# A hybrid layer with expert retrieval on one core: the stages behind the mixers, once for all 520 tokens or in two token groups

## The diff under test

All token-wise stages behind the mixers take a group of tiles: EARLY (tiles 0 and 1) or LATE (tiles 2, 3 and the samples). Both mixers with their sample parts still run for all tokens first. Then the gates, branches, w_out, second norm and queries run for EARLY; beside those queries the first 16 steps of the gather loop run. Then the same stages run for LATE, and in each a number of gather steps (`STEPS_BESIDE`, 232 in all) is woven into the programs of GpSimd, TensorE, ScalarE and VectorE; the other three engines do theirs five steps behind GpSimd. What is left of the loop follows in `finish`. A step is one `peer_u` gather, from step 48 on with the `peer_v` gathers that `wanted` gives: one per step up to step 256. The branch and query weights and w_out are loaded, rounded and split once for each group. Branches now go in strips of 128 columns, the products of gate A's columns moved to the second projection, scores are kept in SBUF, and the retention states of the samples are loaded in their own stage.

```diff
+STEPS_BESIDE = {"open": 16, "gate_a": 16, "gate_b": 26, "branches": 56, "w_out": 33, "norm2": 15, "queries": 86}
...
+class Group:
+    def __init__(self, *tiles):
+        self.tiles, self.rows = tiles, [ROWS[t] for t in tiles]
+        self.at, self.n = tiles[0] * P, sum(ROWS[t] for t in tiles)
+        self.span = slice(self.at, self.at + self.n)
+        self.chunks = sum(r == P for r in self.rows)
+        self.prompt = self.chunks * P
+        self.samples = NS in self.rows
+        self.name = "ab"[int(self.samples)]
...
+EARLY, LATE = Group(0, 1), Group(2, 3, 4)
...
+def staggered(rows, beside, *stages):
+    last = len(rows) + len(stages) - 1
+    for s in range(last):
         for n, stage in enumerate(stages):
-            if 0 <= s - n < NT:
-                stage(s - n, ROWS[s - n])
+            if 0 <= s - n < len(rows):
+                stage(s - n, rows[s - n])
+        beside((s + 1) / last)
...
-def retention_prompt(k, a, o, qk_b, v_b, kb_tok, S_sample):
+def retention_prompt(k, a, o, qk_b, v_b, kb_tok):
...
-                sp.dma_start(S_sample[:, :, :, :].rearrange("p b h v -> p (b h) v"),
-                             a["state_ret"][0].rearrange("b h k v -> k (b h) v")).then_inc(loaded, 16)
-                sp.wait_ge(loaded, 16)
                 sp.wait_ge(s_done, NCH)
...
-def retention_sample(k, a, o, qk_b, v_b, S):
+def retention_sample(k, a, o, g, qk, v_b, S, bg=Idle()):
...
+                sp.dma_start(S[:, :, :, :].rearrange("p b h v -> p (b h) v"),
+                             a["state_ret"][0].rearrange("b h k v -> k (b h) v")).then_inc(loaded, 16)
...
-def gate_and_turn(k, a, name, o_tok, gate, gn, width, hi, lo):
+def gate_and_turn(k, a, name, g_, o_tok, gate, gn, width, hi, lo, extra=(), bg=Idle()):
...
-                for t, r in enumerate(ROWS):
+                for t, r in enumerate(rows):
+                    bg.pool(pool, 0.5 * t / NTG)
                     pool.tensor_tensor(heads(gate, t, r), heads(gate, t, r),
                                        g[0:r, :].unsqueeze(1).to_broadcast([r, H, width]), ALU.mult).then_inc(gained, 1)
                     if t == 0:
                         side.on_gpsimd(pool)
+                bg.pool(pool)
...
+def branches(k, a, g, oa, ob, sel_dram, hi, lo, bg=Idle()):
...
+        tiles = [(br, c) for br in range(2) for c in range(DC)]
+        weights, inner, chunks = (a["w_br_a"][0], a["w_br_b"][0]), (oa, ob), (H, DC)
...
+            def _(sp):
+                for n, (br, c) in enumerate(tiles):
+                    wait(sp, split, n - 1)
+                    sp.dma_start(raw[n % 2][:, 0:chunks[br], :], columns(weights[br], c * P, P)).then_inc(loaded[n % 2], 16)
+                    if n < 2:
+                        sp.dma_start(sel[n][:, :, :], sel_dram[:, n * DC:(n + 1) * DC, g.span]).then_inc(sel_loaded[n], 16)
+            @block.gpsimd
+            def _(pool):
+                bg.pool(pool)
...
+                for n in range(len(tiles) + 1):
+                    if n < len(tiles):
+                        lower(n)
+                    if n:
+                        merge(n - 1)
+                    if n > DC + 1:
+                        lower_x(n - 2 - DC)
+                    bg.dve(dve, n / len(tiles))
...
+            def _(pe):
+                for n, (br, c) in enumerate(tiles):
+                    pe.wait_ge(split, n + 1)
+                    wait(pe, taken, n - 3)
+                    x_hi, x_lo = inner[br]
+                    mm3(pe, k.pb[n % 4][:, 0:g.n], chunks[br], lambda x, i: x[:, i, :], w_hi[n % 2], w_lo[n % 2],
+                        lambda x, i: x[:, i, :], x_hi, x_lo).then_inc(products, 1)
+                    bg.pe(pe, (n + 1) / len(tiles))
...
+def w_out(k, a, g, hi, lo, x_tok, h_tok, bg=Idle()):
...
+                for n in range(steps):
+                    wait(sp, split, n - 1)
+                    sp.dma_start(raw[n % 2][:, :, :], columns(a["w_out"][0], n * WCOLS, WCOLS)).then_inc(loaded[n % 2], 16)
+                    if n == 0:
+                        for t, r in enumerate(g.rows):
+                            x = a["x_prompt"][0, g.tiles[t] * P:(g.tiles[t] + 1) * P, :] if r == P else a["x_sample"][:, 0, :]
+                            sp.dma_start(x_tok[0:r, t, :], x).then_inc(x_loaded, 16)
...
+                def add(n):
+                    cols = slice(n * WCOLS, (n + 1) * WCOLS)
+                    for t, r in enumerate(g.rows):
+                        q = n * count + t
+                        dve.wait_ge(products, q + 1)
+                        dve.tensor_tensor(h_tok[0:r, t, cols], x_tok[0:r, t, cols], k.pb[q % 4][0:r, 0:WCOLS],
+                                          ALU.add).then_inc(taken, 1)
+                        bg.dve(dve, (q + 1) / (steps * count))
...
+def queries(k, a, g, hi, lo, w_raw, keys_in, ex, bg):
...
+                for n in range(2, HP):
+                    sp.wait_ge(split, n - 1)
+                    sp.dma_start(w_raw[n % 2][:, :, :], columns(a["peer_wq"][0], n * P, P)).then_inc(loaded[n % 2], 16)
...
+                for n in range(HP):
+                    lower(n)
+                    if g.samples:
+                        bg.dve(dve, (n + 1) / HP)
+                    elif n in (3, 5):
+                        ex.open(dve, n // 2 - 1)
+                    elif n > 5:
+                        bg.dve(dve, (n - 5) / (HP - 6))
...
+                for n in range(HP):
+                    pe.wait_ge(split, n + 1)
+                    wait(pe, q_done, n - 1)
+                    mm3(pe, k.pb[2 + n % 2][:, 0:g.n], DC, lambda x, c: x[:, c, :], w_hi[n % 2], w_lo[n % 2],
+                        lambda x, c: x[:, c, :], hi, lo).then_inc(products, 1)
+                    if n % 2 == 0 and n:
+                        score(n // 2 - 1)
+                    bg.pe(pe, (n + 1) / HP)
...
+    HELD = 2 * PH
     START, LAG = 3 * TOPK, 3 * TOPK // 2
...
+    HALFWAY, V_HALFWAY = 2 * HK, 13 * TOPK
+    SAMPLES_AT = 24
+    LATER = 3
+    STEPS = SLOTS + LAG
+    BEHIND = {"pool": 0, "dve": 5, "act": 5, "pe": 5}
...
+    def wanted(self, n):
+        if n < self.START:
+            return 0
+        if n < self.HALFWAY:
+            return (n + 1 - self.START) * self.V_HALFWAY // (self.HALFWAY - self.START)
+        if n < self.SLOTS:
+            left = self.SLOTS - self.LAG - self.V_HALFWAY
+            return self.V_HALFWAY + (n + 1 - self.HALFWAY) * left // (self.SLOTS - self.HALFWAY)
+        return n + 1 - self.LAG
+    def allot(self, steps):
+        self.start, self.end = self.end, self.end + steps
+        return self
+    def until(self, engine, part):
+        stop = min(self.STEPS, max(0, self.start + int((self.end - self.start) * part) - self.BEHIND[engine]))
+        first, self.done[engine] = self.done[engine], max(self.done[engine], stop)
+        return range(first, self.done[engine])
...
+    def pool(self, pool, part=1.0):
+        for n in self.until("pool", part):
+            u, i = divmod(n, TOPK)
+            if n < self.SLOTS:
+                if i == 0 and u < self.SAMPLE:
+                    pool.wait_ge(self.idx_ready, self.place[u] + 1)
+                if i == 0 and u == self.SAMPLE:
+                    pool.wait_ge(self.sample_in, 32)
+                wait(pool, self.dotted, n - RING + 1)
+                pool.indirect_dma_start(self.u_row[:, n % RING, :], None, self.a["peer_u"][0],
+                                        bass.IndirectOffsetOnAxis(ap=self.index_of(n), axis=0)).then_inc(self.u_loaded[n % RING], 16)
+            for m in self.downs[n]:
+                wait(pool, self.v_done, m - RING + 1)
+                pool.indirect_dma_start(self.v_row[:, m % RING, :], None, self.a["peer_v"][0],
+                                        bass.IndirectOffsetOnAxis(ap=self.index_of(m), axis=0)).then_inc(self.v_loaded[m % RING], 16)
...
+    def dve(self, dve, part=1.0, also=None):
+        for n in self.until("dve", part):
+            u, i = divmod(n, TOPK)
+            if n < self.SLOTS:
+                self.dot(dve, n)
+            here = self.after.get(u, ())
+            if here and i % (4 // len(here)) == 1:
+                turn = i // (4 // len(here))
+                self.retrieve(dve, here[turn // 4], turn % 4)
+            if i == 4 + self.LATER and 1 <= u <= self.SAMPLE + 1:
+                self.weigh(dve, u - 1)
...
+        def feed_forward(g, hi, lo, ex=None):
+            count = len(g.rows)
+            allot = lambda name: ex.allot(STEPS_BESIDE[name]) if g.samples else idle
+            with ExitStack() as c:
+                w_raw = [k.sb(f"wq_raw{b}_{g.name}", [P, DC, P], F32, c) for b in range(2)]
+                with ExitStack() as c2:
+                    h_tok = k.sb("h_tok_" + g.name, [P, count, D], F32, c2)
+                    with ExitStack() as c3:
+                        w_out(k, a, g, hi, lo, k.sb("x_again_" + g.name, [P, count, D], F32, c3), h_tok, allot("w_out"))
+                    if g.samples:
```

(129 more changed lines are left out.)

938 lines of the change are left out of this document (496 added, 442 removed).

## The computation

```python
def trunk(x, conv_buf, s_delta, s_ret, pos, layer_w, norm_final):
    h = x                                       # D_MODEL = 1024
    m, c_new, sd_new, sr_new = token_mixers(rmsnorm(h, norm_mix), ...)
    h = h + m
    f = peer(rmsnorm(h, norm_ffn), peer_wq, peer_keys, peer_u, peer_v)
    h = h + f
    return rmsnorm(h, norm_final), c_new, sd_new, sr_new

def token_mixers(xn, ...):
    proj = xn @ w_in                            # q, k, v, gates of two mixers, sel_a, sel_b
    o_a, s_delta_new = gated_delta(conv_silu(qkv_a), ...)     # 4 heads, 128 x 128 state
    o_b, s_ret_new = retention(rope(q_b), rope(k_b), v_b, s_ret)   # 4 heads, 128 x 256 state
    o_a = rmsnorm(o_a, gn_a) * silu(gate_a)
    o_b = rmsnorm(o_b, gn_b) * silu(gate_b)
    merged = sigmoid(sel_a) * (o_a @ w_br_a) + sigmoid(sel_b) * (o_b @ w_br_b)
    return merged @ w_out, ...

def peer(h, w_q, keys, u_tab, v_tab):           # per token: 8 heads, top 16 of 128 x 128 experts
    q = (h @ w_q)                               # 8 heads x 2 x 128
    s = einsum('td,kd->tk' per head and half, q, keys)
    eidx, best = top 16 of the sums of the two top 16
    act = gelu(h . u_tab[eidx])
    return sum over 128 picks of softmax(best) * act * v_tab[eidx]
```

## The kernel as it stood

| | before |
|---|---|
| timed, median of 3 | 2565.57 us |
| profiled execution | 2548.55 us, span 2546.8 us |
| busy in the span | PE 77%, VectorE 53%, ScalarE 23%, GpSimd 48% |
| chain that ended last | POOL 21%, DMA 18%, PE 10%, issue 8%, DVE 3% |
| moved | 636.91 MB, of it 545.33 MB by the gathers' queue |
| mean granted TensorE clock | 0.929 |
| loads, issue to landing | wq strip of 512 KB 7.0 us, gathers 6.4 and 6.5 us, w_out strip of 1024 KB 6.6 us, branch strip of 1024 KB 5.1 us, qk_b of 2080 KB 11.8 us |

### One profiled run, no edit

How to read it: one execution, slowest core, us unless ns; L and a number is a source line. 1 busy time by engine, 2 the same in 40 slices (tenths; PEclk the granted TensorE clock), 3 DMA queues, 4 the chain that set the end, 5 groups by cost and what they waited for, 6 DMA issues and landing times.

```text
span 2546.8 us, 24977 instructions
## 1 busy us (share of the span) xinstructions
PE 1948.5 (77%) x8692; PEld 1200.4 (47%) x8692; DVE 1360.1 (53%) x2783; ACT 576.5 (23%) x1167; POOL 1231.6 (48%) x1083
## 2 busy tenths in 40 slices
PE   4989698769786886968877777777767777677778
PEld 3988698459654876953322222222223222222222
DVE  2135453531556434795566666665667666666541
ACT  4223222022101424222211221211122112221221
POOL 0011110010103002367777777777777777777774
PEclk8998799679877987988999999999999999999999
DMA  3311110232131422699999999999999999999997
GB/s 103 103 43 51 45 51 14 71 113 67 46 124 56 167 100 79 218 314 379 405 370 376 377 393 390 379 370 363 384 388 366 378 373 384 344 382 360 392 409 275
DMA packets 247130, 636.91 MB, mean 250 GB/s; under 512 B 21071, under 2 KB 106383, under 8 KB 246626
## 3 DMA queue, kind: packets, MB, share of 16 engines
q0 software_dynamic: 149760, 545.33, 56.3%
q1 hardware_dynamic: 97258, 90.18, 11.3%
HBM read 617.59 MB, written 17.93 MB: 250 GB/s over the span
## 4 chain that ended last, share of the span: by engine, by line
POOL 21%; DMA 18%; PE 10%; issue 8%; DVE 3%; ACT 0%; DVEq 0%; POOLq 0%
DMA v_row<-in_peer_v,ex_eidx 18%; POOL v_row L1661 11%; POOL ex_u_row L1656 10%; PE ps L1712 8%; DVE ex_u_row L1870 2%; PE ps L535 1%; PE ps L536 1%; PE ps L537 1%; DVE ex_w_lo L1804 0%; ACT ex_w_hi L1739 0%; DVE ex_hot L1855 0%; DVE ex_hot L1853 0%; DVE ex_res L1857 0%; ACT ex_keysT L1771 0%; PE ps L1694 0%
## 5 line engine op out<-in xcount | busy, mean ns | idle before, releaser
L1712 PE MATMUL ps<-v_row,ex_spread 128*128 128x512 f32 (+1 forms) x2080 | 1031.4, 624 | 363.4 <-DMA v_row<-in_peer_v,ex_eidx 331.3
L1870 DVE CUSTOM_DVE_ANT_0 ex_u_row<-ex_u_row,x_ffn 128x1024 f32<-128x1024 f32 x512 | 626.3, 1227 | 503.6 <-DMA ex_u_row<-in_peer_u,ex_eidx 499.1
L1712 PEld LDWEIGHTS ps<-v_row,ex_spread 128*128 128x128 f32 (+1 forms) x2080 | 359.7, 190 | 1017.6 <-DMA v_row<-in_peer_v,ex_eidx 709.2
L1656 POOL DMA_INDIRECT ex_u_row<-in_peer_u,ex_eidx x512 | 551.4, 1077 | 213.5 <-issue 150.3
L1661 POOL DMA_INDIRECT v_row<-in_peer_v,ex_eidx x512 | 568.1, 1110 | 161.7 <-issue 94.8
L1756 ACT ACTIVATE ex_spread<-square,ret_tables 128x128 f32<-128x128 f32 (+1 forms) x520 | 184.5, 393 | 676.0 <-PE ps L1712 432.1
L1750 ACT ACTIVATE ret_tables<-ret_tables 128x16 f32<-128x16 f32 (+1 forms) x33 | 7.1, 216 | 427.0 <-DVE ret_tables L1870 427.0
L328 POOL TENSOR_TENSOR x_ffn<-norm_xn,norm_gains_row 128x1024 f32<-128x1024 f32 (+1 forms) x5 | 14.0, 2807 | 178.6 <-ACT norm_xn L283 178.6
L584 POOL TENSOR_TENSOR dp_w_lo<-dp_w_raw,dp_w_hi 128x1024 fp32r<-128x1024 f32 x8 | 19.2, 2406 | 163.7 <-ACT dp_w_hi L610 163.7
L535 PE MATMUL ps<-proj_b_whi,x_lo 128*128 128x256 f32 (+1 forms) x320 | 90.6, 283 | 9.3 <-DVE proj_b_wlo L476 9.3
L584 POOL TENSOR_TENSOR cv_w_lo<-cv_w_raw,cv_w_hi 128x1024 fp32r<-128x1024 f32 x7 | 17.8, 2545 | 152.6 <-ACT cv_w_hi L610 152.6
(11 more groups left out here) (394 smaller groups left out, 3588.4 us busy)
## 6 DMA issues: line engine op xcount, KB each, us to landing
wq_raw<-in_peer_wq SPq DMA_DIRECT2D x16, 512.0 KB, 7.0
ex_u_row<-in_peer_u,ex_eidx POOLq DMA_INDIRECT x512, 6.4
v_row<-in_peer_v,ex_eidx POOLq DMA_INDIRECT x512, 6.5
proj_a_raw<-in_w_in SPq DMA_DIRECT2D x7, 1024.0 KB, 5.2
proj_b_raw<-in_w_in SPq DMA_DIRECT2D x7, 1024.0 KB, 5.2
dp_w_raw<-in_w_in SPq DMA_DIRECT2D x8, 512.0 KB, 4.1
S_sample<-in_state_ret SPq DMA_DIRECT2D x1, 4096.0 KB
out_ret_s<-S_sample SPq DMA_DIRECT2D x4, 1024.0 KB, 4.5
```

The source lines that it names most:

```text
L1656: pool.indirect_dma_start(u_row[:, n % RING, :], None, a["peer_u"][0], bass.IndirectOffsetOnAxis(ap=index_of(n), axis=0)).then_inc(u_loade ...
L1712: ins = pe.matmul(k.pv[t % 2][0:r, c, :], spread[:, n % RING, 0:r], v_row[:, n % RING, c * 512:(c + 1) * 512], start=first, stop=last)
L1870: dve.tensor_tensor_reduce(u, u, x, 1.0, 0.0, ALU.mult, ALU.add, coef[:, n:n + 1]).then_inc(dotted, 1)
```

## Measured

The edit cost 5.1% of the run time.

The changed kernel takes 2693.0 us (median of 10 runs, 2683.69 to 2711.31) against 2564.84 us of the kernel before, timed beside it: a ratio of 1.0506 with a 95% interval of 1.0473 to 1.0540. It is slower by about 128 us, far more than forecast and outside the range.

What follows compares the result with a forecast made beforehand. It took the DMA engines to bound the kernel from the first gather on: 2458 us for the gathers, plus 73 reloads, 20 gates, 20 boundaries and a 17 tail, gave 2588 profiled, 2605 measured; forecast 2598, range 2545 to 2650.

Steps and rivals of the forecast that it cites:

- the lead: Before the gather loop: queries and gathers start some 70 us earlier, with the first gather at 972 us.
- the gates: Two token tiles of five save about 25 us in front; the late ones, paced by DVE, cost about 20.
- the load of the retention states: In front: 4 MB, until now hidden beside the retention, is waited for and costs about 18 us.
- branches: Ahead of the first gather: with two token tiles of five they lose about 20 us.
- w_out: Ahead of the first gather: with two token tiles of five it loses 33 us.
- second norm: Ahead of the first gather: with two token tiles of five it loses 11 us.
- the rest of the loop: After the early queries: the remaining 1,024 gathers at DMA pace need 1,434 us, reaching 2458.
- the early queries: First query stage: about 84 us, ending near 1024, with 16 up-gathers; 22 us of gather work fill it.
- the second load: Late stages: weights loaded again, with selectors and tokens about 23 MB, cost 73 us of a full DMA.
- seven boundaries: Between stages: a barrier each, 2 to 3 us apiece, about 20 us together.
- The step that failed: From the first gather on: DMA engines bind the kernel, at 1.40 us a gather and a 0.99 share.
- its best case: Late stages: reloads and work fit free DMA time, boundaries are covered; 2530, about 2545 measured; faster was given 0.24.

## Afterwards

### Why the prediction was wrong

**The main cause.** The late group's stages are a second pass whose time is hardly hidden beside the gathers. With the gathers of the late gates, branches, w_out and second norm put in a block of their own and those stages run without any, the kernel took 2715.5 us against 2693.0 of the changed kernel; in the profile the stages then last 157 us by themselves and the gathers 383, together 540, where the woven version needs 522. At the plain loop's pace of 1.40 us a gather (500 us for 356 gathers in the kernel before) these 260 gathers are worth 364 us, so 158 us are lost here. Add the late queries (297 us for 172 gathers worth 241) and the early ones (62 us in which only 16 gathers, 22 us' worth, are allotted), and 254 us are lost; with 6 in the rest of the loop, and less the 29 that the kernel before lost in the same way, the gathers need 231 us longer than before in the profiled executions. The lead that this buys is 70 us, because a stage that streams weights does not shrink with its tokens: for two tiles of five the branches took 61 us instead of 86, w_out 37 instead of 69 (from the first load of each stage to that of the next).

**Right: the direction, and the lead, the latter in part by luck.** The prediction had the first gather at 972; it is at 972.7. But its terms miss both ways. It took 25 us off for the gates and put 18 on for the load of the retention states, 7 us less up to the turned retention output; the last piece of that output starts at 832.0 instead of 829.3, 3 us later. From there to the first gather it took off 64 us (branches 20, w_out 33, second norm 11); it is 73 (213.4 to 140.7 us). Two misses of ten and nine us cancel. It had the rest of the loop at DMA pace: 592 gathers took 835 us, 1.41 us each.

**Right in kind, short in size: the early queries.** From the first gather they were put at 52 us, ending near 1024; they took 62 and ended at 1035.

**Wrong: what the late stages cost beside gathers.** The prediction summed 73 us for the second load, 20 for the gates and 20 for seven boundaries, 113 us in all, for the stages up to the end of the late queries. Measured from 1035 to 1854 it is 819 us for 432 gathers worth 605: 214 us. The step that failed is the one behind the sum: that from the first gather on the kernel is bound by the DMA engines, so that the other engines' work is free beside the gathers and next to added bytes only 40 us of gates and boundaries count. In these 819 us the DMA share is 0.86: the engines were busy for 704 us and idle for 115. At the plain loop's 0.99 they would have been idle for 8. So about half of the 214 us is idle DMA time, 107 us where the prediction had 40. The other half is DMA time beyond that of the gathers, where it had 73.

The prediction's arithmetic has slips too: its sum is 2605 us and the forecast 2598, and its best case, 2458 + 50 + 17, is 2525 and not 2530. Neither bears on the miss. The terms one by one:

- The boundaries were put at 2 to 3 us each, for which it showed no row. GpSimd's idle time at the seven is 6.9 to 13.8 us, 69 in sum.
- The second load was put at its full DMA time, 73 us. The hardware queue did take 78 us more of it. But with late stages that load two strips of each weight and use them for all, 14 of the 20.7 MB less, the kernel took 2673.5 us: only 20 less (31 by the ratio) for 49 us of DMA time. In the late branches and w_out, with 7 MB less, the DMA share fell and the length hardly did (202 to 197 and 134 to 135 us): these two stages were not held by the bytes of their loads. The late queries, with 7.3 MB less, became 26 us shorter (297 to 271) at the same DMA share: there the full price was right. The Trainium skill, "DMA: Bandwidth & Descriptors", section "Issuing engines are not separate DMA queues", says that transfers run on the same 16 DMA engines and interleave, whoever started them. With that the late queries agree. The gathers' own packets took 54.0% x 2707.7 = 1462 us of full DMA time, before 56.3% x 2546.8 = 1434, for the same 545.33 MB; with the 14 MB gone it is 54.8% x 2680.4 = 1469, so this rise is not shown to come from the loads.
- The gates and the first stretch were put at 30 us for the early queries (52 us less 22) and 20 for the gates. From the first gather on, 187 us moved 68 gathers, 95 us' worth, with VectorE busy for 144 us. The kernel before moved 112 in its first 187 us. 44 gathers, 62 us, and with them nearly the whole lead are given back here. With 16 more steps beside the early queries and the `peer_v` gathers begun at step 32 instead of 48, a kernel without drains and with the outstanding steps first became 21 us faster (2647.7 against 2668.5 us).

The window of the kernel before that the last point compares with (length; busy PE, PEld, DVE, ACT, POOL with their counts; clock, DMA share, GB/s):

```profile
1043.00:1230.00 187.00, 148.67 (x759) 104.12 (x757) 135.31 (x328) 50.31 (x113) 127.81 (x112) 0.91 0.96 344
```

The DMA share is 0.96 there; in the 187 us of the changed kernel it is 0.67.

**Where the order of work stands.** Late stages and gather steps share the programs of VectorE and TensorE, which take them one after another. At the start of w_out GpSimd waits 17.4 us for a dot that stands in VectorE's program behind the subtraction of two weight strips, the second of which starts to be rounded only at 1378.3, 16.7 us after the stage's first load. Doing the outstanding gather steps first, without drains, moved this hole and did not shorten the kernel (2668.5 against 2659.9 us with the drains alone gone; ratios 1.0383 and 1.0345). Keeping the engines two steps behind GpSimd instead of five gave 8 us (2684.6), and nothing once the drains were gone (2666.0). So it is not the first steps of a stage alone. That the order of work is what keeps the stages exposed is argued from these waits; no run shows it. Which of the later waits between the stage's chain and the steps would have to go for the stages to be hidden was not found out, nor was a kernel tried without any second pass over the queries.

**What remains.** The best kernel tried (no drains, outstanding steps first, more gathers early) still has a ratio of 1.0304 to the kernel before. The gains do not add up: with the hole at the barrier of w_out gone, the hole behind it grew from 17.4 to 19.8 us, and with that one down to 13.1 us the one in the branches grew from 10.3 to 18.1.

### What to carry to other kernels

That a phase is bound by DMA does not say that another stage is hidden beside it. Beside its one query stage the kernel before kept the DMA engines at 0.96 for 187 us; the woven late stages of the changed kernel had them at 0.59 to 0.92, and of 157 us only 18 were hidden. So price such a stage at its length alone until a trace shows otherwise. Splitting tokens into two groups pays again for every stage that streams weights (61 and 37 us for two tiles of five, 86 and 69 for all), so compare the lead with the length of a whole second pass, not with its bytes. Before putting gathers across stage boundaries, look at what the barrier waits for.

### What the runs showed of the hardware

At a block end with GpSimd's drain the queue of indirect gathers ran empty: after the last issue at 1350.5 the DMA share fell from 0.95 to 0.80 and then to 0.00 for 6 us, and the next gather was issued 11.8 us after the last. Without the drain the same two issues lay 2.3 us apart.

In the late gates TensorE was busy for 2.8 us of 44 and 16 of 80, and its granted clock there was 0.52 and 0.56, so mostly at the level of 1.2 GHz. At the start of w_out, after the idle boundary, the first products took 0.41 us each from 1371.6 to 1374.3 us at a granted clock of 0.50, and 0.28 us from 1374.7 to 1375.6 at 1.00; TensorE had done nothing for 22 us before them. In the last 835 us, with TensorE busy three quarters of the time, the granted clock was 0.99.

The same bytes cost different amounts of time in different stages: 7.3 MB less on the hardware queue made the late queries 26 us shorter, 7 MB less made the late branches and w_out together 4 us shorter.
